# Products of constants put in front of ten waits of TensorE in a decoder step

## The chip, the cores and the metric

The kernel runs on one core of one Trainium2 chip. The metric is the device time of one execution in microseconds, the median of several runs. Everything below on the hardware is read from the profile of one execution of the kernel before.

## The reference, cut to what matters

One inference step of a two-layer decoder for 512 prompt rows and 8 x 4 decode rows together, 544 rows of 1024 features. Layer 0 mixes over time by RWKV-7, layer 1 attends (compressed, selected and window branches) over keys and values that are made between the layers. Each layer has a SwiGLU network before and behind its mixer, so there are four of them, each 1024 to 2816 to 1024. Cut to its skeleton:

```python
h = h + 0.5 * swiglu(rms_norm(h, g[0]), w_in[0], w_out[0])          # network 0
h = h + rwkv7_mix(rms_norm(h, g[1]), ...)                           # v, r, k, LoRA, scan, w_o
h = h + 0.5 * swiglu(rms_norm(h, g[2]), w_in[1], w_out[1])          # network 1
kv = rms_norm(h, kv_norm_g) @ kv_w                                  # shared keys and values, compression
h = h + 0.5 * swiglu(rms_norm(h, g[0]), w_in[2], w_out[2])          # network 2 (second layer's weights)
h = h + attend(rms_norm(h, g[1]) @ [w_q, w_gate], shared) @ w_bo
h = h + 0.5 * swiglu(rms_norm(h, g[2]), w_in[3], w_out[3])          # network 3
y = rms_norm(h, final_g)
```

All operands and results are float32. What the change adds computes nothing of this: its products are written to accumulator banks and overwritten.

## The kernel before

Activations lie with features on the 128 partitions and the 544 rows along the free axis, and each product takes 272 of those rows (`HALF`) as its moving operand. The host lays the weights out in tiles of 128 x 128, which SyncE streams into two slots `raw[:, s]` (s is 0 or 1).

Two forms of product occur. The four networks, q and the attention's output projection split weights and activations into a high and a low part of type float32r (`wh`, `wl`, `ring_h`, `ring_l`, `xop_h`, `xop_l`, `xh`, `xl`, `hh`, `hl`) and form three products of parts. ScalarE makes the high parts (L1718, L1729, L1740), VectorE subtracts to get the low ones (L2319, L2327, L2345, L2352, L2359), GpSimd forms sums of operands (L3014 to L3019). The projections to v, r, k, w_o and kv (`project_as_ready`, `project`), the sums of squares (`norm`) and the products with constants take plain float32 operands straight.

The order on each engine is written by hand, and semaphores join the engines: an engine runs its list strictly in order, and `wait_ge` holds everything behind it. TensorE's list around the change is, in order of time:

- `ffn(f)` for f = 0 to 3 runs eight stages: inA, outA, ... inD, outD. The first weight slots of inA go through `plain_slot`: `products(0, ...)` over four j, then a wait for the second half of the slot's weights (`w_split`, released by L2345), then `products(1, ...)`. Each `products` call is 12 products. `PLAIN = (2, 1, 2, 1)` says how many slots of network f go that way, and all others go through `in_slot` (L771). The out stages use `times` (L732).
- `norm(n)` waits until VectorE has added the last squares into `acc` (L2372), and sums over partitions by two products with a matrix of ones (L723). ScalarE takes the root (L1795, with a table load before it), VectorE inverts it (L2376). `norm(0)` runs inside `plain_slot` of network 0 behind j = 1 of slot 1, `norm(1)` behind network 0, `norm(3)` behind network 1, `norm(6)` at the very end, `norm(4)` inside the q stage and `norm(5)` inside network 3.
- Behind `norm(1)`, `project_as_ready("v", ...)` waits for each shifted tile from VectorE (L2554) and multiplies (L922, then L934). Behind `norm(3)`, `project_as_ready("kv", ...)` does so with normalised tiles (L2390).
- Then come the compression (L1454 and on) and transposes of the values (L1476), which ScalarE copies out (L2127), and network 2.
- Then q (`split_stage`, L732 with `xh`, `wh`), the gates (L1490, with ScalarE's sigmoid L2144 between, transposes L1498) and the attention (L1511 and on). Behind the attention, four transposes (L1652) turn the sample outputs, VectorE copies and splits them (L2994, L2997), and `split_stage("bo", ...)` multiplies by the output projection.
- Network 3 and `norm(6)` end TensorE's list. VectorE's L2376 and L2390 and the output transfers follow.

PSUM is one tensor `pst` of eight banks, and each group of products names its bank by hand. `ones` and `const` are plain float32 tiles in SBUF, loaded at the start.

Of the kernel before, what the change touches and what calls it, by code (L numbers as in the profile page):

```python
# [30 lines left out]
FT = DFF // P  # L31
FT_IN = (6, 6, 4, 6)
PLAIN = (2, 1, 2, 1)
OUT_BUF = D
NH, HD, NKV = 16, 64, 4
PAST, PAGE = 256, 128
# [281 lines left out]
def program(nc, I, O):  # L318
    with ExitStack() as ctx:
# [25 lines left out]
        const = sb("const", [P, C_ALL])  # L345
# [10 lines left out]
        pst = ctx.enter_context(nc.psum_tensor("banks", [P, 8, 512], F32))  # L356
# [59 lines left out]
        ones = const[:, C_ONE:C_ONE + P]  # L416
# [288 lines left out]
        def _(pe):  # L705
            mm = pe.matmul
# [6 lines left out]
            def take_split(s, k, ks):  # L713
                pe.wait_ge(w_split[s], ks + 1)
                pe.wait_ge(taken[s], k)

            def norm(n, bank=0):

                if n == 0:
                    pe.wait_ge(const_in, 16)  # L720
                pe.wait_ge(acc_step, EV * (n + 1))
                for half in range(2):
                    last = mm(pst[:, bank + half, 0:HALF], ones, acc[:, half * HALF:(half + 1) * HALF],  # L723
                              start=True, stop=True)
                last.then_inc(sum_done, 1)
# [48 lines left out]
            def plain_slot(name, s, n):  # L774

                f = int(name[-1])
                k0, _, ks = STAGES[name]

                def products(part, bank, j):
                    for odd in range(2):  # L780
                        e = PLAIN_AT[s][part] + odd
                        w = slice((4 * e + j) * P, (4 * e + j + 1) * P)
                        high = (xop_h[f][j][:, odd, :], xop_h[f][j][:, 2, :] if odd else b12_h[f][j][:])
                        low = (xop_l[f][j][:, odd, :], xop_l[f][j][:, 2, :] if odd else b12_l[f][j][:])
                        for wt, x, first, last in ((ring_h, high, j + odd == 0, False), (ring_h, low, False, False),
                                                   (ring_l, high, False, j + odd == 4)):
                            for half in range(2):
                                ins = mm(pst[:, bank + half, 0:HALF], wt[:, w], x[half], start=first, stop=last)  # L788
                    return ins

                pe.wait_ge(taken[s], k0)
                pe.wait_ge(plain_split, plains_before(f) + s + 1)
                for j in range(4):
                    pe.wait_ge(xop_split, 8 * f + order_of(f, j, 0) + 1)
                    last = products(0, 4 * s + 2, j)
                    if s and j == 1 and n is not None:
                        norm(n, 4)
                last.then_inc(plain_done, 1)
                pe.wait_ge(w_split[s], ks + 1)
                if s and n is not None:  # L800
                    pe.wait_ge(root_done, n + 1)
                for j in range(4):
                    last = products(1, 4 * s, j)
                    if PLAIN[f] == 1 and j == 1:
                        norm(n, 6)
                last.then_inc(multiplied[s], 1)
# [79 lines left out]
            def xn_ready(n):  # L886
                return lambda ft: pe.wait_ge(xn_split, DT * n + ft + 1)

            def ffn(f, n=None):
                for c in "ABCD":  # L890
                    in_stage(f"in{c}{f}", n if c == "A" else None)
                    out_stage(f"out{c}{f}")
# [18 lines left out]
            def project_as_ready(name, src, ready, third):  # L911

                k0, pairs, _ = STAGES[name]
                for s in range(2):
                    take(s, k0)
                for ft in range(DT):
                    ready(ft)
                    for s in range(2):
                        for m in range(2):
                            w = raw[:, s, (m * DT + ft) * P:(m * DT + ft + 1) * P]  # L920
                            for half in range(2):
                                last = mm(pst[:, 4 * s + 2 * m + half, 0:HALF], w,  # L922
                                          src[:, ft, half * HALF:(half + 1) * HALF],
                                          start=(ft == 0), stop=(ft == DT - 1))
                        if ft == DT - 1:
                            last.then_inc(multiplied[s], 1)

                def one(s, k, weights):
                    take(s, k)
                    for m in range(2):  # L930
                        for ft in range(DT):
                            w = weights[:, (m * DT + ft) * P:(m * DT + ft + 1) * P]
                            for half in range(2):
                                last = mm(pst[:, 4 * s + 2 * m + half, 0:HALF], w,  # L934
                                          src[:, ft, half * HALF:(half + 1) * HALF],
                                          start=(ft == 0), stop=(ft == DT - 1))
                    last.then_inc(multiplied[s], 1)

                one(0, k0 + 1, third)
                one(1, k0 + 1, raw[:, 1, :])  # L940
                if pairs > 2:
                    with pe.Fori(k0 + 2, k0 + pairs) as k:
                        for s in range(2):
                            one(s, k, raw[:, s, :])
# [15 lines left out]
            norm(1)  # L960


            project_as_ready("v", xs_v, lambda ft: pe.wait_ge(xs_done, ft + 1), v_third)
            pe.wait_ge(lora_in, 16 * 9)
            pe.wait_ge(xs_done, DT + 2)
            pe.wait_ge(taken[0], end_of("v"))
            for half in range(2):
                t = slice(half * HALF, (half + 1) * HALF)
                for ft in range(DT):
                    for rows, w, x in ((slice(0, 64), w_w1, xs_w), (slice(64, 128), w_a1, xs_a)):  # L970
                        last = mm(pst[rows, half, 0:HALF], w[:, ft, :], x[:, ft, t],
                                  start=(ft == 0), stop=(ft == DT - 1))
# [3 lines left out]
            for half in range(2):  # L976
                for ft in range(DT):
                    last = mm(pst[:, 4 + half, 0:HALF], w_g1[:, ft, 0:P], xs_g[:, ft, half * HALF:(half + 1) * HALF],
                              start=(ft == 0), stop=(ft == DT - 1))
# [7 lines left out]
            for ft in range(DT):  # L987
# [5 lines left out]
                for half in range(2):  # L993
                    t = slice(half * HALF, (half + 1) * HALF)
                    mm(pst[:, 4 * e + half, 0:HALF], w_w2[:, ft * P:(ft + 1) * P], sg[0:64, 0, t],
                       start=True, stop=True)
                    last = mm(pst[:, 4 * e + 2 + half, 0:HALF], w_a2[:, ft * P:(ft + 1) * P], sg[64:128, 0, t],
                              start=True, stop=True)
# [22 lines left out]
            for m in range(DT):  # L1021
                s, k = m % 2, k0 + m // 2
# [415 lines left out]

            ffn(1, 2)
            norm(3)  # L1440
            project_as_ready("kv", xn, lambda ft: pe.wait_ge(xn_done, DT + ft + 1), kv_third)


# [34 lines left out]
                last.then_inc(vt_mm, 1)  # L1478
            pe.wait_ge(vt_ev, 10)
            pe.wait_ge(cmp_ev, 8)  # L1480

            ffn(2)
            split_stage("q", xh, xl, xn_ready(0), 4)
            pe.wait_ge(taken[0], STAGES["q"][0] + 2)
            pe.wait_ge(taken[1], STAGES["q"][0] + 2)
# [2 lines left out]
            for ft in range(DT):  # L1488
                for part, t in enumerate(GATE_PARTS):
                    last = mm(pst[64 * part:64 * part + 48, part, 0:t.stop - t.start], wgt[:, ft, :], hT[:, ft, t],  # L1490
                              start=(ft == 0), stop=(ft == DT - 1))
            last.then_inc(gate_mm, 1)
            pe.wait_ge(gate_sig, 1)
            for tl in range(5):
                m = P if tl < 4 else 32
# [154 lines left out]
            for u in range(4):  # L1650
                pe.wait_ge(o_rows, u + 1)
                last = pe.transpose(pst[:, 0, P * u:P * (u + 1)], sample_buf[u][:, 704:832], ident)  # L1652
            last.then_inc(turned, 1)
            split_stage("bo", xh, xl, lambda ft: pe.wait_ge(o_split, ft + 1))
            ffn(3, 5)
            norm(6)
# [1617 lines left out]
```

## Time and profile before

| | us |
|---|---|
| median of 3 runs (2669.31 to 2673.14) | 2670.01 |
| the profiled execution, its own time | 2668.26 |
| its span, first to last instruction | 2666.6 |
| TensorE busy in it | 2465.9 (92%) |
| VectorE busy | 1735.0 (65%) |
| ScalarE busy | 1139.1 (43%) |
| GpSimd busy | 291.1 (11%) |
| mean granted TensorE clock, share of 2.4 GHz | 0.97 |

Busy time of TensorE is modelled: products are pipelined and each is shown from its start to a modelled end, so a mean duration of one is longer than the distance between starts. Prices in the working below are therefore distances between starts, or a stretch divided by its number of instructions. Idle time in square brackets in a timeline is the gap in front of an instruction, with the instruction that ended the wait. The granted clock is 1.00 at 2.4 GHz and 0.50 at 1.2 GHz, and a stretch that mixes the two lies between.

### The profile page before, as it was taken

To read this page: it belongs to the slowest core of one execution; us is meant where nothing else is said; L and a number is where in the kernel's file an instruction comes from. 1 tells how busy PE (TensorE), PEld (TensorE's weight loads), DVE (VectorE), ACT (ScalarE), POOL (GpSimd) and SP (SyncE) were. 2 spreads that over 40 slices of the span, in tenths; PEclk is the share of its full clock that TensorE was granted. 3 is DMA by queue.
4 is the path that set the end of the run, shared out by engine and by line. 5 is a ranking of instruction groups with operands and counts; after the bars stand their busy time and mean duration, and the time that the engine had idled before them with its cause. 6 is when DMAs were issued, how large, how long until landed. Compare 5 with 4: busy or idle time off the path is not lost.

```text
span 2666.6 us, 59407 instructions
## 1 busy us (share of the span) xinstructions
PE 2465.9 (92%) x24725; PEld 2284.3 (86%) x24725; DVE 1735.0 (65%) x2989; ACT 1139.1 (43%) x2202; POOL 291.1 (11%) x351
## 2 busy tenths in 40 slices
PE   6999998997888899999998979999998899899997
PEld 6999996676877758999997879999995668899997
DVE  6787876477444365787873237878755655777796
ACT  5454441333222204554441254534526874535452
POOL 4000000000322322000003130000003431000000
PEclk9999999998999799999999989999999998999999
DMA  5323322011000012233238322332224001232232
GB/s 199 113 81 98 107 79 78 32 64 48 3 3 3 6 68 91 79 101 105 95 105 197 95 81 77 106 105 95 93 76 143 2 18 64 70 105 79 84 113 76
DMA packets 49228, 215.68 MB, mean 81 GB/s; under 512 B 6288, under 2 KB 10512, under 8 KB 33248
## 3 DMA queue, kind: packets, MB, share of 16 engines
q1 hardware_dynamic: 41760, 178.54, 20.5%
q0 software_dynamic: 7264, 34.28, 4.4%
q8 instruction: 146, 2.39, 0.4%
q14 instruction: 58, 0.48, 0.1%
HBM read 202.69 MB, written 12.17 MB: 81 GB/s over the span
## 4 chain that ended last, share of the span: by engine, by line
PE 54%; DVE 6%; ACT 6%; POOL 2%; issue 2%; DMA 0%; DVEq 0%; POOLq 0%; ACTq 0%
PE banks L771 23%; PE banks L732 17%; PE banks L906 2%; PE banks L934 2%; ACT arena L2153 2%; PE banks L922 1%; DVE ring_l L2319 1%; PE banks L1527 1%; PE banks L1454 1%; ACT arena L2101 1%; POOL arena L3084 1%; PE banks L1511 1%; PE banks L788 1%; ACT cmpb L2153 1%; PE banks L1427 1%
## 5 line engine op out<-in xcount | busy, mean ns | idle before, releaser
L771 PE MATMUL banks<-xop_h,ring_h 128*128 128x272 f32 x2296 | 664.1, 289 | 15.9 <-ACT banks L1877 6.6
L771 PE MATMUL banks<-xop_l,ring_h 128*128 128x272 f32 x2296 | 662.3, 288 | 0.0
L771 PE MATMUL banks<-xop_h,ring_l 128*128 128x272 f32 x2296 | 661.2, 288 | 0.0
L771 PEld LDWEIGHTS banks<-xop_h,ring_h 128*128 128x128 f32 x2296 | 434.8, 189 | 19.1 <-DVE ring_l L2319 5.5
L771 PEld LDWEIGHTS banks<-xop_h,ring_l 128*128 128x128 f32 x2296 | 434.5, 189 | 0.0
L771 PEld LDWEIGHTS banks<-xop_l,ring_h 128*128 128x128 f32 x2296 | 433.6, 189 | 0.0
L732 PE MATMUL banks<-hh,wh 128*128 128x272 f32 x1408 | 292.1, 289 | 1.1 <-DVE arena L2497 1.1
L732 PE MATMUL banks<-hl,wh 128*128 128x272 f32 x1408 | 291.1, 288 | 0.0
L732 PE MATMUL banks<-hh,wl 128*128 128x272 f32 x1408 | 289.0, 286 | 0.0
L1718 ACT ACTIVATE ring_h<-arena 128x512 fp32r<-128x512 f32 x328 | 205.9, 628 | 155.5 <-PE banks L771 56.9
L2319 DVE TENSOR_TENSOR ring_l<-arena,ring_h 128x512 fp32r<-128x512 f32 x328 | 224.6, 685 | 3.4 <-ACT ring_h L1718 2.1
L732 PEld LDWEIGHTS banks<-hl,wh 128*128 128x128 f32 x1408 | 221.6, 189 | 0.0
L732 PEld LDWEIGHTS banks<-hh,wh 128*128 128x128 f32 x1408 | 219.9, 188 | 1.3 <-issue 1.3
L732 PEld LDWEIGHTS banks<-hh,wl 128*128 128x128 f32 x1408 | 220.8, 188 | 0.0
L1718 ACT ACTIVATE ring_h<-raw 128x512 fp32r<-128x512 f32 x246 | 154.1, 627 | 105.0 <-DMA raw<-in_w_in 61.9
L2493 DVE SCALAR_TENSOR_TENSOR sg<-banks,rr 128x544 f32<-128x544 f32 x128 | 92.3, 721 | 126.9 <-PE banks L732 126.9
L2319 DVE TENSOR_TENSOR ring_l<-raw,ring_h 128x512 fp32r<-128x512 f32 x246 | 167.9, 682 | 6.5 <-ACT ring_h L1718 6.5
L1729 ACT ACTIVATE wh<-raw 128x768 fp32r<-128x768 f32 (+1 forms) x128 | 99.6, 786 | 148.6 <-DMA raw<-in_w_out 120.6
L2327 DVE TENSOR_TENSOR wl<-raw,wh 128x768 fp32r<-128x768 f32 (+1 forms) x128 | 113.4, 886 | 38.7 <-ACT wh L1729 38.1
L1030 PE MATMUL banks<-arena,raw 128*128 128x272 f32 x512 | 120.4, 394 | 6.9 <-issue 5.5
L1030 PEld LDWEIGHTS banks<-arena,raw 128*128 128x128 f32 x512 | 96.7, 190 | 30.1 <-issue 8.9
L2403 DVE TENSOR_TENSOR hl<-sg,hh 128x544 fp32r<-128x544 f32 x88 | 63.8, 725 | 57.4 <-ACT hh L1829 57.3
(379 smaller groups left out, 4289.7 us busy)
## 6 DMA issues: line engine op xcount, KB each, us to landing
raw<-in_w_in SPq DMA_DIRECT2D x88, 1024.0 KB, 4.9
raw<-in_w_out SPq DMA_DIRECT2D x96, 384.0 KB, 3.1
raw<-in_w_out SPq DMA_DIRECT2D x32, 256.0 KB, 2.7
raw<-in_w_rk SPq DMA_DIRECT2D x8, 1024.0 KB, 4.9
arena<-in_pages_c POOLq DMA_DIRECT2D x32, 256.0 KB, 9.0
raw<-in_w_kv SPq DMA_DIRECT2D x5, 1024.0 KB, 5.1
raw<-in_w_o SPq DMA_DIRECT2D x4, 1024.0 KB, 4.8
raw<-in_w_q SPq DMA_DIRECT2D x4, 1024.0 KB, 5.1
```

The costliest lines, as they stand in the source:

```text
L732: ins = mm(pst[:, bank + half, 0:HALF], wt[:, s, w], a[:, half * HALF:(half + 1) * HALF], start=first, stop=last)
L771: ins = mm(pst[:, bank, 0:HALF], wt[:, w], x, start=first, stop=last, skip_group_check=True)
L906: last = mm(pst[:, 4 * s + 2 * m + half, 0:HALF], w, src[:, ft, half * HALF:(half + 1) * HALF], start=(ft == 0), stop=(ft == DT - 1))
L934: last = mm(pst[:, 4 * s + 2 * m + half, 0:HALF], w, src[:, ft, half * HALF:(half + 1) * HALF], start=(ft == 0), stop=(ft == DT - 1))
L1030: last = mm(pst[:, 2 * w0 + half, 0:HALF], w, src[:, ft, half * HALF:(half + 1) * HALF], start=(ft == 0), stop=(ft == DT - 1))
L1718: act.activation(ring_part(ring_h, e), weight_part(s, e), ACT.Copy)\
L1729: act.activation(wh[:, s, o:o + cols], raw[:, s, 0:cols], ACT.Copy).then_inc(w_hi[s], 1)
L2153: ins = act.activation(ap, ap, ACT.Exp, bias=stats[:, x, 1, 3 * p + n:3 * p + n + 1], accum_out=stats[:, x, 2, 3 * p + n:3 * p + n + 1])
L2319: ins = dve.tensor_tensor(ring_part(ring_l, e), weight_part(s, e), ring_part(ring_h, e).bitcast(F32), ALU.subtract)
L2327: dve.tensor_tensor(wl[:, s, o:o + cols], raw[:, s, 0:cols], wh[:, s, o:o + cols].bitcast(F32), ALU.subtract).then_inc(w_split[s], 1)
L2403: dve.tensor_tensor(hl[f][:, t, :], sg[:, s, :], hh[f][:, t, :].bitcast(F32), ALU.subtract)\
L2493: dve.scalar_tensor_tensor(out=halves(sg[:, s, :]), in0=src, scalar=factor, in1=halves(rr[:]), op0=ALU.mult, op1=ALU.mult)\
```

## The change

A helper `keep_clock(bank, n)` issues n products of `ones` (128 x 128) with the first 256 columns of `const` into a PSUM bank that holds nothing live. They stand ahead of a wait in TensorE's list, without a semaphore of their own:

- in `norm(n)`, ahead of the wait for `acc`: 24, 12, 0, 12, 0, 0, 12 for n = 0 to 6;
- in `plain_slot`, ahead of the wait for the second half of the weights: 20 in slot 1 of network 2, 24 in slot 0 of network 3;
- 30 ahead of v, 24 ahead of kv, 28 ahead of network 2, 8 ahead of q, 9 ahead of the wait for the gates' sigmoid, 10 ahead of the output projection of the attention.

Together that is 213 products. Nothing is removed or moved, and no wait is added.

```diff
--- before.py
+++ after.py
@@ -31,6 +31,8 @@
 FT = DFF // P
 FT_IN = (6, 6, 4, 6)
 PLAIN = (2, 1, 2, 1)
+NORM_FILL = (24, 12, 0, 12, 0, 0, 12)
+PLAIN_FILL = {(2, 1): 20, (3, 0): 24}
 OUT_BUF = D
 NH, HD, NKV = 16, 64, 4
 PAST, PAGE = 256, 128
@@ -714,10 +716,16 @@
                 pe.wait_ge(w_split[s], ks + 1)
                 pe.wait_ge(taken[s], k)
 
+            def keep_clock(bank, n):
+
+                for _ in range(n):
+                    mm(pst[:, bank, 0:256], ones, const[:, 0:256], start=True, stop=True)
+
             def norm(n, bank=0):
 
                 if n == 0:
                     pe.wait_ge(const_in, 16)
+                keep_clock(2 if bank == 0 else bank, NORM_FILL[n])
                 pe.wait_ge(acc_step, EV * (n + 1))
                 for half in range(2):
                     last = mm(pst[:, bank + half, 0:HALF], ones, acc[:, half * HALF:(half + 1) * HALF],
@@ -796,6 +804,7 @@
                     if s and j == 1 and n is not None:
                         norm(n, 4)
                 last.then_inc(plain_done, 1)
+                keep_clock(4 * s, PLAIN_FILL.get((f, s), 0))
                 pe.wait_ge(w_split[s], ks + 1)
                 if s and n is not None:
                     pe.wait_ge(root_done, n + 1)
@@ -960,6 +969,7 @@
             norm(1)
 
 
+            keep_clock(2, 30)
             project_as_ready("v", xs_v, lambda ft: pe.wait_ge(xs_done, ft + 1), v_third)
             pe.wait_ge(lora_in, 16 * 9)
             pe.wait_ge(xs_done, DT + 2)
@@ -1438,6 +1448,7 @@
 
             ffn(1, 2)
             norm(3)
+            keep_clock(2, 24)
             project_as_ready("kv", xn, lambda ft: pe.wait_ge(xn_done, DT + ft + 1), kv_third)
 
 
@@ -1478,8 +1489,10 @@
                 last.then_inc(vt_mm, 1)
             pe.wait_ge(vt_ev, 10)
             pe.wait_ge(cmp_ev, 8)
+            keep_clock(7, 28)
 
             ffn(2)
+            keep_clock(2, 8)
             split_stage("q", xh, xl, xn_ready(0), 4)
             pe.wait_ge(taken[0], STAGES["q"][0] + 2)
             pe.wait_ge(taken[1], STAGES["q"][0] + 2)
@@ -1490,6 +1503,7 @@
                     last = mm(pst[64 * part:64 * part + 48, part, 0:t.stop - t.start], wgt[:, ft, :], hT[:, ft, t],
                               start=(ft == 0), stop=(ft == DT - 1))
             last.then_inc(gate_mm, 1)
+            keep_clock(7, 9)
             pe.wait_ge(gate_sig, 1)
             for tl in range(5):
                 m = P if tl < 4 else 32
@@ -1651,6 +1665,7 @@
                 pe.wait_ge(o_rows, u + 1)
                 last = pe.transpose(pst[:, 0, P * u:P * (u + 1)], sample_buf[u][:, 704:832], ident)
             last.then_inc(turned, 1)
+            keep_clock(7, 10)
             split_stage("bo", xh, xl, lambda ft: pe.wait_ge(o_split, ft + 1))
             ffn(3, 5)
             norm(6)
```

## Rows read from the trace of the kernel before

**Rows 1.** Waits of TensorE (line waited for, releaser: total us, times, longest)
```profile
PE banks L788 <- DVE ring_l L2345: 35.9, 4, 16.7
PE banks L723 <- DVE acc L2372: 15.8, 4, 6.7
```

**Rows 2.** TensorE by stretch: kv, v, kv's beginning (length, busy, instructions, clock, DMA)
```profile
1456.87:1515.54 58.67, 58.67 (x257) 1.00 0.44 123
414.42:445.88 31.46, 31.46 (x128) 0.93 0.01 2
1425.71:1456.87 31.16, 31.16 (x129) 0.95 1.04 214
```

**Rows 3.** Timeline around norm(0), TensorE, then ScalarE (start, length, [idle before])
```profile
41.34 2.15 PE L723 MATMUL banks<-acc,const 128*128 128x272 f32 x4 [6.68 <-DVE acc L2372]
...
56.37 0.39 PE L771 MATMUL banks<-xop_h,ring_h 128*128 128x272 f32 x1 [2.27 <-DVE sg L2411]
...
46.98 0.72 ACT L1795 ACTIVATE rr<-banks,eps 128x544 f32<-128x544 f32 x1
48.01 0.63 ACT L1718 ACTIVATE ring_h<-raw 128x512 fp32r<-128x512 f32 x1 [0.32 <-PE banks L788]
```

**Rows 4.** Timeline of TensorE from the end of network 0 to v
```profile
402.46 0.41 PE L732 MATMUL banks<-hl,wh 128*128 128x272 f32 x2
402.71 0.41 PE L732 MATMUL banks<-hh,wl 128*128 128x272 f32 x2
406.15 1.18 PE L723 MATMUL banks<-acc,const 128*128 128x272 f32 x4 [3.02 <-DVE acc L2372]
414.42 9.85 PE L922 MATMUL banks<-arena,raw 128*128 128x272 f32 x33 [7.09 <-DVE arena L2554]
```

**Rows 5.** Timeline of TensorE from norm(3) to kv
```profile
1418.43 1.98 PE L723 MATMUL banks<-acc,const 128*128 128x272 f32 x4 [3.02 <-DVE acc L2372]
1425.71 8.47 PE L922 MATMUL banks<-arena,raw 128*128 128x272 f32 x29 [5.31 <-DVE arena L2390]
```

**Rows 6.** Timeline into network 2: ScalarE's last copy, then TensorE
```profile
1559.97 2.76 ACT L2127 ACTIVATE arena<-banks 128x256 f32<-128x256 f32 x10
...
1570.60 0.57 PE L788 MATMUL banks<-xop_h,ring_h 128*128 128x272 f32 x1 [8.42 <-DVE ring_l L2345]
...
1596.21 0.59 PE L788 MATMUL banks<-xop_h,ring_h 128*128 128x272 f32 x1 [5.03 <-DVE ring_l L2345]
...
1603.85 0.29 PE L771 MATMUL banks<-xop_h,ring_h 128*128 128x272 f32 x1
```

**Rows 7.** Timeline of TensorE at the start of q
```profile
1953.18 0.49 PE L732 MATMUL banks<-xh,wh 128*128 128x272 f32 x2 [2.06 <-issue]
...
1960.80 1.08 PE L723 MATMUL banks<-acc,const 128*128 128x272 f32 x4
```

**Rows 8.** Timeline from the gates to the first scores, TensorE, then VectorE
```profile
2011.56 0.37 PE L1498 MATMUL banks<-const,arena 48*128 48x48 f32 x5 [1.88 <-ACT arena L2144]
2012.76 3.58 PE L1511 MATMUL banks<-arena 64*128 64x512 f32 x8 [0.83 <-DVE g_p L2873]
...
2012.74 1.84 DVE L2885 COPY sg<-arena 64x32 f32<-64x32 f32 x16
2014.88 0.69 DVE L2902 CUSTOM_DVE_ANT_0 arena<-banks,arena 128x512 f32<-128x512 f32 x1 [0.31 <-PE banks L1511]
```

**Rows 9.** Timeline of TensorE at the start of the output projection
```profile
2216.28 0.79 PE L732 MATMUL banks<-xh,wh 128*128 128x272 f32 x2 [2.24 <-DVE xl L2997]
```

**Rows 10.** All engines there by stretch (PE, PEld, DVE, ACT, POOL, then clock)
```profile
2207.20:2220.60 13.40, 10.49 (x86) 8.79 (x87) 8.62 (x13) 7.89 (x15) 0.00 (x0) 0.50 0.23 79
```

**Rows 11.** Timeline of TensorE in slot 0 of network 3
```profile
2282.65 0.59 PE L788 MATMUL banks<-xop_h,ring_h 128*128 128x272 f32 x1 [5.72 <-DVE ring_l L2345]
...
2291.01 0.28 PE L771 MATMUL banks<-xop_h,ring_h 128*128 128x272 f32 x1
```

**Rows 12.** Timeline of TensorE at norm(6), the last of its list
```profile
2652.82 1.18 PE L723 MATMUL banks<-acc,const 128*128 128x272 f32 x4 [3.02 <-DVE acc L2372]
```

## The prediction

> **What bounds the kernel now.** Two numbers of the profile page come first: TensorE is busy for 92% of the span, and the chain that ended last runs mostly through its products. A wait of TensorE is thus paid in full unless it is filled with useful work, and anything that holds TensorE longer is paid too. Next is the list of TensorE's waits: its two dearest entries are the waits for split weights in the networks' first slots and for the sums of squares [rows 1], and the change puts its products there and at a few others. Then the timeline around each place tells three things: how long TensorE is idle, when the wait ends, and how fast the products behind it run. Last, the clock by stretch: it stays at 1.00 through kv's dense plain float32 products, but is mixed at the beginning of v and kv, behind waits [rows 2]. So a wait costs twice: the idle time, and then products at 1.2 GHz.
>
> **What one added product costs.** Nothing is removed, so the only possible gain is the clock. Everything hangs on the price of a filling product against the length of its wait. `ones` and `const` are plain float32, as are the operands of `norm`, v and kv. `norm` calls two products and shows four instructions [rows 3 to 5]: a plain float32 product is two instructions, where a float32r product is one. The kv stretch has one instruction per 58.67/257 = 0.228 us at full clock and 272 columns [rows 2]. Scaled to 256 columns that is 0.215 us, and with a fixed 2 to 3 ns in it 0.216: a filling product takes 0.432 us at 2.4 GHz and 0.86 at 1.2. No row shows 256 columns of these operands alone. The ends are 0.430 by pure scaling and 0.456 if a product of 256 cost as much as one of 272; I take 0.432. The 213 products are 92 us.
>
> The nearest rows without the doubling are the float32r products: two per 0.25 us [rows 4], or 0.125 each. The Trainium skill, page "TensorE: Matmul & The Clock Gate", section "Back-to-back issue gap", gives about 109 ns for a product of 256 columns at full clock, without regard to the operands' type; by it all the filling would be an estimated 23 us and fit in every wait. This case's plain float32 rows cost over four times that, and the trace decides.
>
> **Place by place.** The modelled end of a product lies 0.16 us behind the moment the next could start (0.41 long, 0.25 apart) [rows 4], so filling starts that much ahead of the idle time shown. Overshoot is filling minus idle minus 0.16. Against it stands what low clock had cost and now doesn't. Dense float32r products cost 0.125 us each, a `norm` 0.92 (four instructions).
>
> 1. norm(0): 24 products, 10.37 us, against 6.68 idle [rows 3]: overshoot 3.5. The norm and 24 products behind it ran at half clock from 41.34 to about 47.75; they now run from 44.9 to 48.8. ScalarE's root doesn't suffer: it waits for its table until 46.98 [rows 3], and the new sum is there at 46.1. But the second half of the slot, and ScalarE's L1718, released by these products, are 1.0 us late, and through VectorE so is the product at 56.37. +1.0. The lower end is -0.7, if the low clock behind 56.37 goes away too; the upper is 1.3.
>
> 2. norm(1) and v: 12 products, 5.18 us, against 3.02 idle [rows 4]: the norm is 2.0 late. Then norm 0.92 and filling of 30, 12.96 us: v begins at 406.15 + 2.0 + 0.92 + 12.96 = 422.0 and not 414.42. Its first tile is ready at about 416.4, so the wait has been over for 5.6 us. Gain: v's 128 instructions took 31.46 us where 29.2 to 29.3 would do at full clock [rows 2], 2.1. Net 7.6 - 2.1 = +5.5. TensorE is without gaps from there into the LoRA products, so nothing gives it back.
>
> 3. norm(3) and kv: the same with 24 products. From the old norm start, 2.0 + 0.92 + 10.37 = 13.3, against 1425.71 - 1418.43 = 7.28 before [rows 5], less 1.8 of clock (31.16 against 29.3) [rows 2]: +4.2.
>
> 4. Network 2: 28 products, 12.1 us. They start when ScalarE's last copy ends, about 1562.8, and end at 1574.9, and the products come 4.3 behind 1570.60 [rows 6]. Up to the next wait there are 144 products, 18.1 us at full clock: TensorE is there at 1593.0 (before, some 1591.0). The filling of 20, 8.64 us, ends at 1601.6 where the wait ended at 1596.21, so the waiting room is overrun by 5.4. The 48 products behind it took 7.64 us to 1603.85 [rows 6], now 6.0: 1607.6. Both fillings together +3.7. The weights that end the wait come by GpSimd and ScalarE, not from TensorE, so they don't move with it.
>
> 5. q: 8 products, 3.46 us, against 2.06 idle: overshoot 1.24. 48 products took 7.62 us [rows 7], now 6.0. Net -0.4, the one place that gains.
>
> 6. Gates: 9 products, 3.89 us, against 1.88 [rows 8]: the transposes are 1.85 late. VectorE copies L2885 for 1.84 us behind them and begins the masked scores right then [rows 8], so the lateness stays while TensorE's scores run twice as fast. +1.5, between 0 and 2.
>
> 7. Output projection: 10 products where the clock is already low, and it stays low to about 2220.6 [rows 10]. All at half clock they would take 8.6 us, all at full 4.3, against 2.24 idle [rows 9]. When the clock would rise no row shows, so I take the middle, 6.5 us from 2213.9, done at 2220.4. Before, the start at 2216.28 with low clock to 2220.6 equals a full-clock start at 2218.4. +2.0, between -0.2 and 4.1.
>
> 8. Network 3: 24 products, 10.37, against 5.72 [rows 11]: overshoot 4.5. The 48 products and norm(5) took 8.36 us to 2291.01, and need 6.9 at full clock: -1.4. +3.1, and norm(5)'s root and VectorE's inverse follow.
>
> 9. norm(6): as norm(1), +2.0 [rows 4, 12]. The tail behind it is ScalarE and VectorE, for which the clock is nothing.
>
> Sum: 1.0 + 5.5 + 4.2 + 3.7 - 0.4 + 1.5 + 2.0 + 3.1 + 2.0 = 22.6 us. No place adds a semaphore; what is queued behind each filling is TensorE's own list alone, and the DMAs and other engines wait for that as before. The profiled execution took 2668.26; the median of the runs is 1.75 above it. So 2668.26 + 22.6 + 1.75 = 2692.6, say 2692. With the ends of price and places the likeliest case has its own range, 2684 to 2699.
>
> **The rivals.**
>
> A: each filling product is a single instruction of 0.216 us. Then every filling but that of the output projection fits its wait: 5.2 in 6.7, 2.6 in 3.0, 6.5 in 7.1, 5.2 in 5.3, 6.0 in 7.8, 4.3 in 5.0, 5.2 in 5.7 [rows 3 to 6, 11]. Gains by the places: 0.2 + 2.1 + 2.6 + 0 (network 2's first half runs into the next wait) + 1.75 + 1.7 + 0.5 + 0.5 + 1.4 = 10.8, which gives 2659. For it speaks how closely the numbers fit; against it, four instructions for two products of the same types [rows 3 to 5]. If all else is linear in the price, the sum is nought at 0.432 - 22.6/213 = 0.33 us per product: cheaper than that and the kernel is faster. By the skill's formula above the time would end on this side too. Chance 0.07.
>
> B: the lateness is partly taken up later, by waits for something that TensorE doesn't set. The place where I see it is the wait in network 2, and I have counted that; but waits on VectorE's weight splits stand behind most stages. Half the sum: 2681. Against it: the chain runs through TensorE on the greater part. Chance 0.07.
>
> C: products of constants don't hold the clock. Then the gains from the clock fall away, some 13 us over the places, and filling behind the moment of each fall costs double: all of it would be 92 us more, half of it 46. About 2692 + 13 + 46 = 2751. Kv's products, of the same instruction, held 1.00 over 58 us [rows 2]; no row has constant data. Chance 0.03.
>
> **How the numbers follow.** Forecast 0.83, A 0.07, B 0.07, C 0.03. The range reaches from B's half-sum to the upper ends of price and places: 2680 to 2700. This leaves out A and C and a little of the forecast's edges. Slower or faster counts from 0.2%, 5.3 us, about what a measurement of this kernel can tell from no change: slower is the forecast, C and most of B, 0.91; faster is A, 0.07; the same 0.02.
>
> **What would show it.** In the profile after: two instructions per filling product, 426 in all, 0.216 us apart at full clock. v's first product is ready for over 5 us when it starts, kv's over 3; the idle time in front of the products behind a filling is near nought, and what ended it is TensorE itself. The clock is 1.00 behind each filling. TensorE's busy time grows by some 65 to 80 us: the places' lateness and of the idle time that is filled. I am wrong if the fillings end ahead of their waits (A), if the clock falls during them (C), or if TensorE's later waits shrink by as much as the fillings overrun (B).

## The result, and the profile after

The kernel with the added products takes 2688.76 us (median of 4 runs, 2685.82 to 2689.99) against 2670.0 for the kernel before: a ratio of 1.0068, 95% interval 1.0057 to 1.0080, so 18.8 us slower. The prediction was 2692, with a range from 2680 to 2700. The profiled execution took 2687.67 with a span of 2686.0, 19.4 longer than the span before.

First the added line alone, L722 in the profile after (times it occurs: shortest/median/longest ns of one; first and last start):

```profile
L722 PE MATMUL banks<-const x426: 377/379/483, 33.4 to 2672.2; 128*128 128x256 f32 x142
```

213 products are 426 instructions, as `norm` had hinted [rows 3 to 5]. Next TensorE's longest waits after (line waited for, releaser: total us, times, longest):

```profile
PE banks L796 <- DVE ring_l L2360: 16.4, 1, 16.4
PE banks L1541 <- ACT arena L2187: 7.2, 21, 0.3
PE banks L1027 <- DVE arena L2625: 6.8, 1, 6.8
```

L796 is L788 of before, and L731 is L723. Of the four waits for split weights one is left, the start of the kernel, and the sums of squares are gone from the top of the list [rows 1]. The waits are filled, and yet the time is longer: the timeline of TensorE shows why (start, length, [idle before], releaser). L931 and L943 are L922 and L934 of before.

```profile
33.41 10.52 PE L722 MATMUL banks<-const 128*128 128x256 f32 x48
43.77 1.08 PE L731 MATMUL banks<-acc,const 128*128 128x272 f32 x4
...
403.16 5.34 PE L722 MATMUL banks<-const 128*128 128x256 f32 x24
408.34 1.08 PE L731 MATMUL banks<-acc,const 128*128 128x272 f32 x4
409.26 13.11 PE L722 MATMUL banks<-const 128*128 128x256 f32 x60
422.21 29.50 PE L931 MATMUL banks<-arena,raw 128*128 128x272 f32 x128
451.54 0.39 PE L943 MATMUL banks<-arena 128*128 128x272 f32 x1
...
1573.02 12.35 PE L722 MATMUL banks<-const 128*128 128x256 f32 x56 [0.60 <-ACT arena L2142]
1585.03 0.48 PE L796 MATMUL banks<-xop_h,ring_h 128*128 128x272 f32 x1
...
2227.98 0.80 PE L1666 MATMUL banks<-const,arena 128*128 128x128 f32 x4
2228.61 4.48 PE L722 MATMUL banks<-const 128*128 128x256 f32 x20
2232.74 0.60 PE L740 MATMUL banks<-xh,wh 128*128 128x272 f32 x2
...
2259.03 0.52 PE L740 MATMUL banks<-xh,wh 128*128 128x272 f32 x2 [1.89 <-DVE wl L2264]
```

The first tile for v is ready at 415.58 + 0.79 = 416.37 (VectorE):

```profile
415.58 0.79 DVE L2569 SCALAR_TENSOR_TENSOR arena<-arena,const 128x544 f32<-128x544 f32 x1
```

Three things are to be seen. One filling instruction comes each (43.77 - 33.41)/48 = 0.216 us, so a product is 0.432. The useful products start where the filling ends, with no idle time in brackets, v 5.8 us behind its first tile: what they wait for is now TensorE's own filling. And v's 128 instructions take 451.54 - 422.21 = 29.33 us where they took 31.46 [rows 2]: the clock is up, as the stretches of the filling and of v say (length; busy us and instructions of PE, PEld, DVE, ACT, POOL; then granted clock, DMA share, GB/s).

```profile
409.26:422.21 12.95, 12.95 (x62) 11.40 (x61) 11.72 (x21) 0.71 (x1) 0.00 (x0) 1.00 0.05 20
422.21:451.54 29.33, 29.33 (x129) 24.32 (x128) 28.10 (x55) 1.14 (x2) 0.57 (x1) 1.00 0.01 2
```

Over the whole span TensorE is busy for 2535.2 us, 69 more than before.

To compare the traces place by place, take the same two marks in both, and the distance between them. The first mark is the moment at which filling can begin, the second an instruction behind the place at which all its effect has been felt. The nine places hold the twelve waits that the change fills (the title's ten is a miscount).

| place | marks | before | after | change | predicted |
|---|---|---|---|---|---|
| 1 norm(0) | filling to the wait at 56.37 | 21.87 | 22.92 | +1.05 | +1.0 |
| 2 norm(1), v | filling to L934 | 42.91 | 48.38 | +5.47 | +5.5 |
| 3 norm(3), kv | filling to L934 | 41.46 | 45.79 | +4.33 | +4.2 |
| 4 network 2 | end of L2127 to L771 at 1603.85 | 41.12 | 44.98 | +3.86 | +3.7 |
| 5 q | filling to norm(4) | 9.84 | 9.47 | -0.37 | -0.4 |
| 6 gates | filling to the transposes L1652 | 203.40 | 204.65 | +1.25 | +1.5 |
| 7 output projection | L1652 to the wait for `wl` at 2244.45 | 31.53 | 31.05 | -0.48 | +2.0 |
| 8 network 3 | filling to L771 at 2291.01 | 14.24 | 17.30 | +3.06 | +3.1 |
| 9 norm(6) | filling to L723 | 3.18 | 5.18 | +2.00 | +2.0 |

The changes add up to 20.2. The remaining -0.8 to the 19.4 of the span lies outside the places: norm(0)'s wait began 1.08 earlier after than before, at 33.41 instead of 34.49, where the change has put nothing yet, and the stretches between the places are 0.3 longer together.

### The profile page after: what moved, and what is told of

It is laid out like the page before. It is cut to its first block, busy times and chain, and to the rows that moved or that the text cites. A ratio compares the mean times of both kernels' runs of the same rounds, so it can differ in the third digit from the quotient of the medians.

```text
span 2686.0 us, 60258 instructions
## 1 busy us (share of the span) xinstructions
PE 2535.2 (94%) x25151; PEld 2346.4 (87%) x25151; DVE 1735.3 (65%) x2989; ACT 1138.5 (42%) x2202; POOL 290.8 (11%) x351
## 4 chain that ended last, share of the span: by engine, by line
PE 56%; DVE 5%; ACT 5%; issue 2%; POOL 1%; DMA 0%; DVEq 0%; ACTq 0%; POOLq 0%
PE banks L779 22%; PE banks L740 17%; PE banks L722 2%; PE banks L915 2%; PE banks L943 2%; ACT arena L2168 2%; PE banks L796 1%; DVE ring_l L2334 1%; PE banks L931 1%; PE banks L1541 1%; PE banks L1465 1%; ACT arena L2116 1%; POOL arena L3099 1%; ACT cmpb L2168 1%; PE banks L1437 1%
## 5 line engine op out<-in xcount | busy, mean ns | idle before, releaser
L779 PE MATMUL banks<-xop_h,ring_h 128*128 128x272 f32 x2296 | 662.2, 288 | 19.5 <-ACT banks L1901 6.7
L779 PE MATMUL banks<-xop_l,ring_h 128*128 128x272 f32 x2296 | 660.3, 288 | 0.0
L779 PE MATMUL banks<-xop_h,ring_l 128*128 128x272 f32 x2296 | 659.3, 287 | 0.0
L779 PEld LDWEIGHTS banks<-xop_h,ring_h 128*128 128x128 f32 x2296 | 432.6, 188 | 23.5 <-issue 6.4
L779 PEld LDWEIGHTS banks<-xop_h,ring_l 128*128 128x128 f32 x2296 | 432.4, 188 | 0.0
L779 PEld LDWEIGHTS banks<-xop_l,ring_h 128*128 128x128 f32 x2296 | 431.5, 188 | 0.0
```

The source lines that it names most:

```text
L779: ins = mm(pst[:, bank, 0:HALF], wt[:, w], x, start=first, stop=last, skip_group_check=True)
```

## The experiments

The theory to test: a filling product is two instructions and costs 0.432 us, what overruns a wait goes to the end in full, and what the wait gives back is only the clock. The rivals: the lateness is partly taken up later (B), the products are harmful by something other than their length, or the low clock that one profile of before shows is not there in every execution. All kernels are built from the kernel after, differ only in what the diffs show, and are compared with the kernel before on the same chip. Three chips were used, on which the kernel before had medians of 2669.8, 2669.5 and 2667.6, and over more runs it spread wider than in the first comparison: 2664.1 to 2675.5 over 23 runs on the first of them. So ratios with their intervals are what counts.

**Half of the products.**

```diff
-NORM_FILL = (24, 12, 0, 12, 0, 0, 12)
-PLAIN_FILL = {(2, 1): 20, (3, 0): 24}
+NORM_FILL = (12, 6, 0, 6, 0, 0, 6)
+PLAIN_FILL = {(2, 1): 10, (3, 0): 12}
...
-            keep_clock(2, 30)
+            keep_clock(2, 15)
```

and in the same way 12 ahead of kv, 14 ahead of network 2, 4 ahead of q, 5 at the gates and 5 at the projection, 107 products in all.

> Every filling count is halved (norm 12, 6, 6, 6; network slots 10 and 12; v 15, kv 12, network 2 14, q 4, gates 5, projection 5), nothing else is changed. Theory: the loss of the change is filling that overruns its wait, at 0.432 us per product; 106 to 107 products are 46 us and fit in nearly all the waits of the kernel before, so only the gain from the clock is left, some 11 us: 2657 to 2661 us. First rival: the loss comes from having filling at all (issue, memory or bank traffic), in proportion to its time: half of the change's 18.8 us stays, about 2679. Second rival: the gain from the clock is not real, since later waits take it back: 2669 to 2671.

Measured: 2659.5 us, ratio 0.996 (0.9948 to 0.9972), 10 us faster than before. The timeline of TensorE around v and kv:

```profile
402.60 2.75 PE L722 MATMUL banks<-const 128*128 128x256 f32 x12
405.79 1.19 PE L731 MATMUL banks<-acc,const 128*128 128x272 f32 x4 [0.43 <-DVE acc L2387]
406.81 6.64 PE L722 MATMUL banks<-const 128*128 128x256 f32 x30
414.06 10.32 PE L931 MATMUL banks<-arena,raw 128*128 128x272 f32 x44 [0.61 <-DVE arena L2569]
...
443.47 8.87 PE L943 MATMUL banks<-arena 128*128 128x272 f32 x38
```

The filling ends 0.43 and 0.61 us before the wait does, and v starts 11.46 us behind the beginning of the filling, exactly as far as without filling [rows 4]. Place 2 takes 40.87 instead of 42.91, and place 3 takes 39.08 instead of 41.46. What they save is the clock: in the profile of before, v's first 4.16 us ran at 0.50.

```profile
414.42:418.58 4.16, 4.16 (x9) 3.13 (x10) 4.02 (x12) 0.00 (x0) 0.00 (x0) 0.50 0.02 4
```

So the same products give back 2.0 and 2.4 us when they fit, and cost 5.5 and 4.3 when they are twice as many.

**The same 213 products, half as wide.**

```diff
-                    mm(pst[:, bank, 0:256], ones, const[:, 0:256], start=True, stop=True)
+                    mm(pst[:, bank, 0:128], ones, const[:, 0:128], start=True, stop=True)
```

> The change's counts, 213 products, but each with 128 columns of const and not 256. Theory: a product costs its columns, 2 x 128 x 2 / 2.4 GHz plus a few ns, about 0.22 us, so that this is the halved filling in another form: 2657 to 2661 us, within 1.5 us of the run with halved counts, and starts of the filling's instructions 0.109 us apart. Rival: a product has a fixed cost that 128 columns don't halve (0.33 us each or more): then the filling still overruns and the time is 2670 to 2680.

Measured: 2658.8, ratio 0.996 (0.9946 to 0.9974). The filling ahead of v, 60 instructions:

```profile
407.70 6.86 PE L722 MATMUL banks<-const 128*128 128x128 f32 x60
414.96 1.38 PE L931 MATMUL banks<-arena,raw 128*128 128x272 f32 x5 [0.40 <-DVE arena L2569]
```

Some 0.11 us for one instruction, and the wait ends behind the filling again. The number of instructions is that of the change, and only their length differs: the loss was the length.

**Half as many again.**

```diff
-            keep_clock(2, 30)
+            keep_clock(2, 45)
```

and every other count times 1.5 as well (13 at the gates, where 9 stood), 319 products.

> All counts half as high again, 319 products in place of 213. Every wait is overrun already at 213, so by the theory that an overrun goes to the end in full each of the 106 more products costs its 0.432 us: 45.8 more than the change's 2688.8, 2731 to 2738. If later waits took up half of an overrun, 2709 to 2715; if the added length met further waits that are not yet used up, anything between.

Measured: 2731.94, ratio 1.0239 (1.0224 to 1.0255). Against the change's ratio of 1.0068 that is 0.0171 of some 2669, or 45.6 us for 106 products: 0.430 each. The two intervals leave some 5 us either way, and the spans of the two profiles, 2731.2 and 2686.0, are 45.2 apart. Rival B falls here, for no later wait took up anything that can be measured.

**v alone.** Only the 12 products ahead of `norm(1)` and the 30 ahead of v, all others at 0.

```diff
-NORM_FILL = (24, 12, 0, 12, 0, 0, 12)
-PLAIN_FILL = {(2, 1): 20, (3, 0): 24}
+NORM_FILL = (0, 12, 0, 0, 0, 0, 0)
+PLAIN_FILL = {}
```

> Only the 12 products ahead of norm(1) and the 30 ahead of v, both at the length that the change gives them. Theory (the overrun stays to the end): the time of before and 5.7 us, 2674 to 2677, and the first of v's products starts 7.8 us later than without. Rival (later waits take up half of it): 2671.5 to 2673.5. Rival (the overrun vanishes in a later wait): 2669 to 2671.

Measured: 2676.02, ratio 1.0028 (1.0018 to 1.0038), that is 4.8 to 10.1 us more than before. Its profiled execution was the fastest of its nine (2669.87), and shows the place nevertheless:

```profile
408.37 13.11 PE L722 MATMUL banks<-const 128*128 128x256 f32 x60
421.32 2.91 PE L931 MATMUL banks<-arena,raw 128*128 128x272 f32 x12
...
450.65 1.54 PE L943 MATMUL banks<-arena 128*128 128x272 f32 x6
```

Its filling began at 402.27, so the place took 48.38 us, the same as in the kernel with all fillings, and 5.47 more than before. One place's overrun reaches the end by itself; the interval begins at 2674.3, above the 2673.5 that half of it being taken up would allow.

**The output projection alone.** All counts 0 but the 10 at the projection.

> Only the 10 products ahead of the attention's output projection, all other counts 0. In the changed kernel this place lost nothing (-0.5 us between the marks around it) where the prediction had +2.0, and the clock was already at 1.00 there. Theory: the place itself still has the clock of the kernel before when nothing in front of it is changed, low from about 2207 on; part of the filling then runs at 0.43 us per instruction and the start of the projection is 1.5 to 4 us late: 2671 to 2674 us. Rival: the clock at that place is not the same from execution to execution, or the filling itself brings it up at once; then the place gives -1 to +0.3 us: 2669 to 2670.5.

Measured: 2668.02, ratio 0.9992 (0.9983 to 1.0001): no loss of 3 us, against the theory of the late start as it was put there, and a little below the rival's range as well. The trace says more than the time. Up to 2213 us this program issues what the kernel before issues, and still its clock is another. The stretch that was at 0.50 in the profile of before [rows 10], then q, the gates, the first scores and the projection (timeline):

```profile
2207.20:2220.60 13.40, 11.73 (x159) 9.93 (x151) 9.84 (x19) 10.17 (x19) 0.00 (x0) 1.00 0.22 81
```

```profile
1955.60 0.49 PE L740 MATMUL banks<-xh,wh 128*128 128x272 f32 x2 [2.07 <-issue]
1961.81 1.08 PE L731 MATMUL banks<-acc,const 128*128 128x272 f32 x4
...
2012.57 0.37 PE L1512 MATMUL banks<-const,arena 48*128 48x48 f32 x5 [1.88 <-ACT arena L2159]
2013.77 1.99 PE L1525 MATMUL banks<-arena 64*128 64x512 f32 x8 [0.83 <-DVE g_p L2888]
```

The waits of 2.07 and 1.88 us are there, unfilled, and behind them the clock stays up: q's first products take 6.21 us and not 7.62 [rows 7], the eight scores 1.99 and not 3.58 [rows 8]. So at q, at the scores and ahead of the projection the low clock in the profile of before is not there in every execution. How the clock goes behind the projection's own wait can't be seen here, as this kernel fills it. The next runs put that to the test.

**The three short waits, filled as in the change.** 8 at q, 9 at the gates, 10 at the projection, all others 0.

> Only the 8 products ahead of q, 9 ahead of the gates' sigmoid and 10 ahead of the output projection, as the change has them. By the steps of the two profiles (0.4 gained at q, 1.3 to 1.5 lost at the gates, 0.5 gained at the projection) it is 2669.5 to 2671.5. Theory that the clock behind these waits falls in some executions only, so that in the others nothing is given back and the overruns of 1.24, 1.85 and 1.4 us are paid in full: 2671.5 to 2674. If filling always paid there: under 2669.

Measured: 2673.0, ratio 1.0015 (1.0006 to 1.0025), so 1.6 to 6.7 us slower: more than the 0.4 by which the table's places 5 to 7 differ between the two profiles, and inside what was expected if the clock mostly stays up there by itself and the overruns are paid.

**Half of the products, and the short waits unfilled.** As the first kernel, but 0 at q, the gates, the projection and norm(6).

> About half the added products, and only in front of the waits of 3 us and more (three sums of squares, v, kv, network 2, the two first slots); none ahead of q, the gates, the output projection and the last norm. In a run that fills the output projection alone, the waits of 2 us ahead of q and the gates are unfilled, and yet the clock stays at full speed behind them, unlike in the profile of before: 7.62 us against 6.21 for the first 48 products and the norm in q, 3.58 against 1.99 for the eight score products. Theory: behind waits of 2 us the clock falls in some executions only, so filling them saves 0 to 3 us on the mean, and this kernel is at 2660 to 2662.5 us, 0 to 3 above the kernel with half of all products (2659.5). Rival: the low clock there is the rule, as in the profile of before, and its price of 1.75 at q, 1.7 at the gates and about 2 at the projection comes back: 2664 to 2666.

Measured: 2662.4, ratio 0.9977 (0.9967 to 0.9986). That is at the upper end of what the theory expected, and the interval (2660.7 to 2665.7) also reaches into the rival's range. By the ratios, 6 of the 10.7 us that half the products gain come from the waits that are filled here too, and the rest of 4 to 5 can't be told safely from nothing: the two intervals overlap a little. Its q, gates and projection, unfilled:

```profile
1949.92 0.49 PE L740 MATMUL banks<-xh,wh 128*128 128x272 f32 x2 [2.07 <-issue]
1956.13 1.08 PE L731 MATMUL banks<-acc,const 128*128 128x272 f32 x4
...
2008.08 3.79 PE L1525 MATMUL banks<-arena 64*128 64x512 f32 x8 [0.82 <-DVE g_p L2888]
...
2214.65 0.49 PE L740 MATMUL banks<-xh,wh 128*128 128x272 f32 x2 [2.24 <-DVE xl L3012]
```

Here the clock fell at the scores (3.79) and not at q (6.21). Over the four profiles with these waits unfilled (before, the projection alone, v alone, this one), it had fallen behind q's in one and at the scores in two. The projection's own wait of 2.24 us is another matter. Three of the four leave it unfilled, and all three ran at low clock there: before already ahead of it [rows 10], v alone and this one from about 1 us behind it. First v alone, then this one:

```profile
2219.38:2222.80 3.42, 3.42 (x17) 3.42 (x16) 3.36 (x6) 3.42 (x5) 0.00 (x0) 0.50 0.01 5
2215.53:2218.95 3.42, 3.42 (x17) 3.42 (x17) 3.42 (x6) 3.42 (x5) 0.00 (x0) 0.50 0.02 5
```

Behind the longer waits, 4.6 to 8.4 us ahead of v, kv, network 2 with its second slot, and network 3, the products began at low clock in every profile that left them unfilled.

**Counts fitted to the waits.** 15, 7, 7 for norms 0, 1, 3 and 0 for norm(6); 16 and 13 in the slots; 16, 12 and 17 ahead of v, kv and network 2; 5, 4 and 5 at q, the gates and the projection.

> Each count is the longest that ends inside its wait as the trace of the kernel before shows it, at 0.432 us per product: norm 15, 7, 7, 0; network slots 16 and 13; v 16, kv 12, network 2 17, q 5, gates 4, projection 5. Theory of the overrun: all gain, no lateness, 2656 to 2660 us, at or a little under the halved counts. Rival, that filling costs in proportion to its time: 112 products are 48 us, slower than before by half of the change's loss, about 2679. If it is over 3 us slower than the halved counts, some wait moved when the clock did and is overrun again; the mark behind that place shows it.

Measured: 2663.15, ratio 0.9973 (0.9963 to 0.9983), twelve runs from 2655.1 to 2668.2. (The counts add up to 117 products, where the expectation says 112.) It missed its range, and its median was 3.6 above that of half. The two profiled executions are 6.2 apart in their spans. Of this, 1.07 us is already there ahead of v, which starts at 415.13 and not 414.06, since network 0 ended 1.07 later. Another 3.2 lie between v's start and the end of network 1 (1002.17 us long against 998.94), where nothing differs between the two kernels. From v's first L943 product to the last product ahead of norm(3), where no kernel here adds anything, the thirteen profiles reach from 966.96 (the refit below) to 972.64 us (this one). In its profile the clock was also at 0.50 ahead of the output projection, and the five products there took 3.62 us in place of 2.16. So a single profile can't show that fitting closer is worse, and the intervals don't separate the two either.

**A refit of half, beside half once more.** 16 ahead of network 2, 14 in its second slot, 4 at the gates.

```diff
-PLAIN_FILL = {(2, 1): 10, (3, 0): 12}
+PLAIN_FILL = {(2, 1): 14, (3, 0): 12}
...
-            keep_clock(7, 14)
+            keep_clock(7, 16)
```

> The kernel with half of all products once more, beside the next one on the same chip. It gave 2659.5 with an interval of 7 us either way about its ratio; theory: 2658 to 2661.5 again. If its first time was a lucky draw of the stretches where the clock falls in some executions only: 2662 to 2664, as for the kernel that leaves the short waits unfilled.

> The kernel with half of all products, but 16 instead of 14 ahead of network 2, 14 instead of 10 in its second slot and 4 instead of 5 at the gates. Theory: half leaves 1.95 us idle in that slot, and the 48 products behind it still take 7.65 us where 6.0 would do; with the wait filled 1.4 to 1.6 are gained, so 1 to 2 below the kernel with half beside it. Rival: the next wait takes it up and there is no difference (within 1 us).

(The interval named there is mis-stated: half's ratio has about 3 us either way.) Measured: half again 2656.4, ratio 0.996 (0.9946 to 0.9974), the same ratio as at first; its time lies below the range named because the kernel before has 2667.6 on this chip. The refit 2656.7, ratio 0.9965 (0.9951 to 0.9978). The place itself, first in the first profile of half:

```profile
1585.12 4.48 PE L722 MATMUL banks<-const 128*128 128x256 f32 x20
1591.55 0.40 PE L796 MATMUL banks<-xop_h,ring_h 128*128 128x272 f32 x1 [1.95 <-DVE ring_l L2360]
1599.20 0.29 PE L779 MATMUL banks<-xop_h,ring_h 128*128 128x272 f32 x1
```

and the refit:

```profile
1581.99 6.21 PE L722 MATMUL banks<-const 128*128 128x256 f32 x28
1588.42 0.39 PE L796 MATMUL banks<-xop_h,ring_h 128*128 128x272 f32 x1 [0.23 <-DVE ring_l L2360]
1594.55 0.29 PE L779 MATMUL banks<-xop_h,ring_h 128*128 128x272 f32 x1
```

The 48 products behind the wait take 6.13 us in place of 7.65, and 11.18 us further on, at the next wait for ScalarE's copies (1.6 in both), the 1.5 us are still there, and up to q's filling, 347.2 and 347.1 us behind L779, nothing takes them back. The wait of some 1.9 us that half leaves here is one behind which the clock fell each time: in all four profiles that have it (half twice, half as wide, the short waits unfilled) the 48 products take 7.64 to 7.66 us. In the medians they don't show: five runs each, spread over 4 and 7 us, don't resolve 1.5. Whether the refit is better stays open.

**Closer still, with a new place.** The refit with 13 for norm(0), and three more products in network 0, ahead of a wait of 1.84 us behind which the clock had fallen.

```diff
                 last.then_inc(multiplied[s], 1)
+                if f == 0 and s == 1:
+                    pe.wait_ge(gate_scaled[0], 1)
+                    keep_clock(2, 3)
```

> Counts that end just ahead of each wait's end, by the idle time that the kernel with half the products still shows: 16 ahead of network 2 and 14 in its second slot, where half left 1.37 and 1.95 us idle and the clock still fell to 0.83 behind the second; 4 at the gates; and 3 new products in network 0, ahead of a wait of 1.84 us behind which the clock is at 0.63 for four microseconds. Theory (what is left to gain is the clock behind waits that half leaves unfilled): 1.4 at the second slot of network 2, about 1.3 in network 0 and 0.3 elsewhere, 2655 to 2658. Rival (half has all there is; the fits cost as much as they give, as in the fitted kernel): 2659 to 2662.

The three products also alter the results for the prompt rows, for a reason that stays open, so this is not a kernel to use; the amount of work is as it was. Measured: 2662.05, ratio 0.9975 (0.9964 to 0.9985), so the rival's outcome. TensorE's waits from 55 to 400 us, first in half, then here, where L1892 has become L1895 (line waited for, releaser: total us, times, longest):

```profile
PE banks L779 <- DVE sg L2426: 1.8, 1, 1.8
PE banks L779 <- ACT banks L1901: 1.3, 1, 1.3
PE banks L779 <- ACT banks L1883: 0.6, 1, 0.6
PE banks L779 <- ACT banks L1892: 0.6, 1, 0.6
```

```profile
PE banks L779 <- ACT banks L1895: 3.2, 2, 2.7
PE banks L779 <- ACT banks L1904: 1.7, 1, 1.7
PE banks L779 <- ACT banks L1886: 0.8, 2, 0.6
```

The wait of 1.8 is filled, the products behind it run faster, and meet ScalarE's copies between accumulator banks sooner: 5.7 us of waits for ScalarE in place of 2.5, where the filled wait was 1.8. In this stretch TensorE isn't what is late, and a faster clock buys little. Network 0 even ended 4.15 us later than in half (filling for norm(1) from 406.75 against 402.60, and 403.87 in half's second profile); how much of that is due to the new place, one profile can't say.

## Why the prediction was right, and where it was not

The forecast's step that carried everything was the price: two instructions for a plain float32 product, 0.216 us each. The trace after has 426 instructions 0.216 apart, and the kernel with 1.5 times the products puts 0.430 us on each one added. The signs that were named came too: v's first product was ready 5.8 us before it started, and TensorE's busy time grew by 69 us. The Trainium skill, page "TensorE: Matmul & The Clock Gate", section "Back-to-back issue gap", gives about 109 ns for 256 columns; here one instruction takes twice that and a product has two of them, so the estimate from the page, a faster kernel, was the wrong side, and the row of `norm` the right one.

Rival A, one instruction a product, had 2659: that is what half as many and half as wide products do measure, 2659.5 and 2658.8. Its premise wasn't this kernel's, and its list of gains agrees with half in the sum more than place by place. v and kv gave 2.0 and 2.4, near the list's 2.1 and 2.6. But network 2's second slot, 1.75 in the list, gave nothing (7.65 for the products behind the wait, 7.64 before), and the output projection, 0.5 in the list, gave 2.3 (29.20 from L1652 to the wait for `wl`, 31.53 before). Rival B is refuted by the kernel with v alone and by the one with 319 products. Rival C is refuted by the trace after: during and right behind every filling the granted clock is 1.00, so constants held it here as other operands do.

Places 1 to 6, 8 and 9 came out within 0.25 us of their terms. The mis-sized term is place 7, +2.0 with a range from -0.2 to 4.1, which measured -0.48. The step that failed there was "products where the clock is already low, and it stays low to about 2220.6" [rows 10]. After, the clock was 1.00 there, so the ten products took 4.1 us and not 6.5. The case that the term assumed does occur, as the fitted kernel's profile shows, but not in this execution. And the -0.48 is against an execution whose clock was low all through that spot. Against those that entered the place at full clock unfilled the ten products cost a little: from L1652 to the wait for `wl` 31.05 (this change) and 31.04 (alone) against 30.90 with the short waits unfilled and 30.73 with v alone, whose rows are

```profile
2218.22 0.49 PE L740 MATMUL banks<-xh,wh 128*128 128x272 f32 x2 [2.24 <-DVE xl L3012]
...
2245.91 0.52 PE L740 MATMUL banks<-xh,wh 128*128 128x272 f32 x2 [1.88 <-DVE wl L2264]
```

behind L1652 at 2215.18. Those two lost time to the clock as well, which fell 1 us behind the wait. With five products, as in half, which end inside the wait, it took 2236.30 - 2207.10 = 29.20. So filling this wait was worth some 1.5 us, and the ten products spent it on their overrun of 4.32 - 2.24 - 0.16 = 1.9.

The terms for q and the gates were right against the two profiles, and right partly by luck. Each subtracted a gain of clock (1.62 at q, 0.35 at the gates) that exists only in executions in which the clock has fallen there. Against the profiles with v alone and with the projection alone, where it hadn't, q cost 1.0 (9.47 against 8.44 in both) and the gates 2.0 to 2.2 (204.65 against 202.63 and 202.49). With the 0.3 at the projection that is about 3.5, and the three short places together did cost 1.6 to 6.7 us and not the 0.4 between the two profiles. The forecast's own +3.1 for them lies in there too, but by other steps. kv's +4.33 is likewise against an execution that was quick there: unfilled, place 3 took 41.46 in before and 42.0 to 42.8 in the three other profiles. The 22.6 of the sum became 20.2 by the place table: 2.5 by place 7, the rest small. With the 0.8 outside the places, that is why the prediction lay 3.2 above the median.

## What to carry to other kernels

Filling a wait to hold the clock pays by what runs slowly behind it, here 2 us at v, where 4.2 us had run at half the clock, and costs whatever is longer than the wait: price the filling instruction from a row with the same operand type, and keep it shorter than the wait, with something to spare. What a closer fit is worth these runs didn't resolve. The same idea was 19 us slower with 213 products and 10 to 11 us faster with half of them. Before crediting a gain of clock to a wait, see whether the stretch is slow in more than one execution, and whether TensorE is what is late behind it.

## What the runs showed of the hardware that was not expected

Behind a wait of about 2 us TensorE's clock fell in some executions of the same instructions and not in others: with the same wait of 2.07 us ahead of q unfilled, the products up to norm(4) took 7.62 us once and 6.21 three times; with 1.88 and 0.83 us around the gates the eight scores took 3.58 and 3.79 in two profiles and 1.99 in two. At other places a wait of that length brought the fall each time: 2.24 us ahead of the output projection in three profiles of three, and 1.85 to 1.97 us left in network 2's second slot in four of four. So neither the length of a short wait nor one profile says what it costs; why the places differ was not tested. The changing clock may be part of why the kernel before spreads over 11 us from run to run; that was not tested by itself either.

Products that read the same two constants again and again held the clock at 1.00 like any others, at 0.216 us for 256 columns and 0.11 for 128: in none of the twelve profiles with filling did it fall during one. Where it was already low when the filling began, ahead of the output projection in the fitted kernel and in the last one, eight of the ten filling instructions ran at 0.50.
